# The output gate of the last FFN half applied to three blocks of weights instead of four blocks of sums

### What does this kernel compute?

```python
def residual_post_norm(x, y, gate, weight, gain, bias):
    return layer_norm(DN_ALPHA * x + weight * gate[:, None, :] * y, gain, bias)

def swiglu(h, w_in, w_out):
    gate, up = jnp.split(h @ w_in, 2, axis=-1)
    return (jax.nn.silu(gate) * up) @ w_out
...
    x = residual_post_norm(x, swiglu(modulate(x, m, 2), ffn2_w_in, ffn2_w_out), m[:, 8], FFN_HALF, ln_gain[2], ln_bias[2])
```

### What does the change do?

The three jobs of the last half get a multiplication by the gate, in place in `w_raw`, on VectorE, one job ahead of the split of the job before it. Their copies to `w_hi` on ScalarE and their subtractions wait for it through a new semaphore. In the last half `add_output` no longer multiplies the four blocks of sums; the other halves are as they were.

```diff
+def gated(i):
+
+    return i < len(JOBS) and JOBS[i][:4] == ("L2", "out", 1, 1)
...
                 act.wait_ge(s_loaded[i % 2], 32 * (i // 2) + 32)
                 if n:
                     act.wait_ge(s_done[s], n)
+                if gated(i):
+                    act.wait_ge(s_gated, JOBS[i][4] + 1)
...
                 dve.wait_ge(s_hi[s], n + 1)
+                if gated(i):
+                    dve.wait_ge(s_gated, JOBS[i][4] + 1)
...
+            def gate_weights(i):
+
+                if not gated(i):
+                    return
+                raw = weights(i)[0].rearrange("p (k c) -> p k c", c=W)
+                dve.wait_ge(s_loaded[i % 2], 32 * (i // 2) + 32)
+                dve.wait_ge(s_gate, GATE["lat", 2] + 1)
+                gate = gate_b[:, W:2 * W].unsqueeze(1).to_broadcast([P, raw.shape[1], W])
+                nc.vector.tensor_tensor(raw, raw, gate, ALU.mult).then_inc(s_gated, 1)
...
                 dve.wait_ge(s_gate, GATE[gate] + 1)
-                link(nc.vector.tensor_tensor(bank, bank, gate_b[:, half * W:(half + 1) * W], ALU.mult))
+                if key[:3] != ("L2", 1, 1):
+                    link(nc.vector.tensor_tensor(bank, bank, gate_b[:, half * W:(half + 1) * W], ALU.mult))
...
                             split_lo(i + 2)
+                            gate_weights(i + 3)
                             between(tag, b)
```

More of the change, by code:

```diff
@@ L533, in build @@
         s_m = sem("merged_ready")
+        s_gated = sem("last_half_weights_gated")
         s_se = sem("silu_exp_ready")
```

### Where does the old version spend its time?

The page is one execution under the profiler, slowest core; times in us unless marked ns, Lnnn a source line. Parts: engine busy times, 40 slices in busy tenths (PEclk is TensorE's granted clock), DMA queues, the critical chain, the costliest instruction groups (busy, mean ns, idle before and its releaser), DMA issues.

```text
span 1393.8 us, 17764 instructions
## 1 busy us (share of the span) xinstructions
PE 1343.0 (96%) x7333; PEld 1128.3 (81%) x7333; DVE 749.1 (54%) x1009; ACT 518.7 (37%) x716; POOL 86.5 (6%) x91
## 2 busy tenths in 40 slices
PE   6999999999999999999999999999889999999996
PEld 3777778888789999887887788887688888888885
DVE  6434325666655686545136778777744333433346
ACT  4425211222212545635235555555553221222220
POOL 3000000000000000000101121120000000000000
PEclk9999999999999999999999999999989999999998
DMA  9865455565554665453022112114225223433211
GB/s 299 261 181 162 138 170 166 162 183 174 174 181 121 177 184 154 159 173 121 22 76 61 46 47 61 47 46 151 61 61 151 83 83 110 102 91 110 87 61 60
DMA packets 199231, 172.89 MB, mean 124 GB/s; under 512 B 6426, under 2 KB 166760, under 8 KB 199152
## 3 DMA queue, kind: packets, MB, share of 16 engines
q1 hardware_dynamic: 188968, 133.82, 33.4%
q0 software_dynamic: 9984, 37.85, 8.2%
q10 hardware_dynamic: 200, 0.09, 0.0%
HBM read 169.65 MB, written 2.10 MB: 123 GB/s over the span
## 4 chain that ended last, share of the span: by engine, by line
PE 79%; DVE 9%; ACT 6%; issue 5%; DMA 1%; ACTq 0%; SPq 0%; DVEq 0%
PE ps L1761 24%; PE ps L1763 24%; PE ps L1762 24%; ACT w_hi L762 2%; DVE w_lo L1174 1%; ACT hfull L791 1%; DVE xl L1242 1%; PE ps L1787 1%; PE ps L2187 1%; PE ps L1797 1%; PE ps L1806 1%; DVE glu L1315 1%; DVE xl L1249 1%; PE ps L1987 1%; DMA w_raw<-ffn_w_in 0%
## 5 line engine op out<-in xcount | busy, mean ns | idle before, releaser
L1761 PE MATMUL ps<-h_hi,w_lo 128*128 128x512 f32 (+1 forms) x1120 | 394.3, 352 | 10.4 <-DVE h_lo L1235 5.6
L1762 PE MATMUL ps<-h_lo,w_hi 128*128 128x512 f32 (+1 forms) x1120 | 389.7, 348 | 0.0
L1763 PE MATMUL ps<-h_hi,w_hi 128*128 128x512 f32 (+1 forms) x1120 | 389.7, 348 | 0.0
L1174 DVE TENSOR_TENSOR w_lo<-w_raw,w_hi 128x2048 fp32r<-128x2048 f32 (+2 forms) x110 | 244.1, 2221 | 215.8 <-ACT w_hi L762 215.7
L762 ACT ACTIVATE w_hi<-w_raw 128x2048 fp32r<-128x2048 f32 (+2 forms) x110 | 203.9, 1854 | 354.6 <-PE ps L1763 337.4
L1761 PEld LDWEIGHTS ps<-h_hi,w_lo 128*128 128x128 f32 x1120 | 213.8, 191 | 42.4 <-issue 7.0
L1763 PEld LDWEIGHTS ps<-h_hi,w_hi 128*128 128x128 f32 x1120 | 213.7, 191 | 26.9
L1762 PEld LDWEIGHTS ps<-h_lo,w_hi 128*128 128x128 f32 x1120 | 213.8, 191 | 25.3
L1761 PE MATMUL ps<-h_hi,half_lo 128*128 128x512 f32 (+1 forms) x272 | 101.8, 374 | 2.1 <-issue 0.9
L1315 DVE TENSOR_TENSOR glu<-ps,glu 128x512 f32<-128x512 f32 (+1 forms) x66 | 39.4, 597 | 113.1 <-ACT glu L820 113.1
L1763 PE MATMUL ps<-h_hi,half_hi 128*128 128x512 f32 (+1 forms) x272 | 97.6, 359 | 0.0
(11 more groups left out here) (265 smaller groups left out, 1823.3 us busy)
## 6 DMA issues: line engine op xcount, KB each, us to landing
w_raw<-ffn_w_in SPq DMA_DIRECT2D x132, 512.0 KB, 5.2
ada_block<-w_ada POOLq DMA_DIRECT2D x34, 1024.0 KB, 5.8
w_raw<-ffn_w_out SPq DMA_DIRECT2D x60, 512.0 KB, 4.0
half_raw<-w_mix_in SPq DMA_DIRECT2D x48, 256.0 KB, 3.3
w_raw<-w_mix_in SPq DMA_DIRECT2D x8, 512.0 KB, 4.2
w_raw<-ffn_w_out SPq DMA_DIRECT2D x12, 256.0 KB, 4.1
w_raw<-w_mix_out SPq DMA_DIRECT2D x6, 512.0 KB, 5.6
xl<-x SPq DMA_DIRECT2D x4, 512.0 KB, 5.3
```

Of the source, the lines that this page charges most:

```text
L1174: nc.vector.tensor_tensor(lo, raw, hi.bitcast(F32), ALU.subtract).then_inc(s_lo[s], 1)
L1761: nc.tensor.matmul(dst, s_low, m_high, start=start, stop=False)
L1762: nc.tensor.matmul(dst, s_high, m_low, start=False, stop=False)
L1763: return nc.tensor.matmul(dst, s_high, m_high, start=False, stop=stop)
```

### How fast was the old version?

| what | value |
|---|---|
| median of the runs before | 1396.91 us (1396.23 to 1397.34) |
| the profiled execution, its own time | 1395.64 us |
| its span in the profile | 1393.8 us |
| PE (TensorE matmul) busy | 1343.0 us (96%) |
| DVE (VectorE) busy | 749.1 us (54%) |
| ACT (ScalarE) busy | 518.7 us (37%) |
| chain that ended last | PE 79%, DVE 9%, ACT 6%, issue 5% |

### What was expected?

TensorE was taken to bound the kernel almost everywhere, but VectorE alone its end. Four gate passes of 0.73 us removed there give 2.9 us, with the added multiplications hidden: 1396.91 - 2.9 = 1394.0 us, between 1393.3 and 1395.0.

### Did it help?

The kernel needs nearly the same time, 0.23% less.

| what | before | after |
|---|---|---|
| median of 15 runs each on the same chip | 1396.26 us (1394.54 to 1401.46) | 1393.69 us (1391.28 to 1395.89) |
| ratio after to before, 95% interval | | 0.9977 [0.9967, 0.9986] |
| span of the profiled execution | 1393.8 us | 1391.9 us |
| from VectorE's first pass over the first token tile of the last half to the end of the span | 24.07 us | 21.22 us |

The change makes the kernel faster by 0.23%, which is 3.2 us of 1396.26 (1.95 to 4.6 by the interval); the two medians alone differ by 2.57 us. The ratio compares all runs and not only the medians. The median before is now that of 15 runs, among them the three that gave 1396.91 us.

The account below looks back on a forecast made before the run.

Parts of the forecast that it names:

- VectorE alone sets the end, and a turn falls from 5.27 to 4.54 us: From 1369.73 us VectorE alone forms the chain; without the 0.73 us gate pass, each token tile takes 4.54 us.
- The sum, 4 x 0.73 = 2.9 us: Last half's four token tiles: one gate pass of 0.73 us less in each, 2.9 us in all, all on the path.
- TensorE completes the fourth tile just as VectorE comes to it, and a larger gain would not have been: Fourth token tile: VectorE reaches it at 1383.35 us, TensorE completes it at about 1383.3, so this limits the gain.
- The multiplications of weights are hidden, the third with some 2.6 us to spare: Ahead of the tail: two multiplications fall in VectorE's idle time; the third leaves some 2.6 us before TensorE's need.
- The third job's split: On VectorE behind the third multiplication of weights: forecast to end at about 1364.4 us, before TensorE's need at about 1367.0.
- The way to be slower, a multiplication that takes 12 us: Third job's weights: a 12 us multiplication makes them 7.0 us late, time 1401.0 us; chance of slower 0.02.
- The time, 1396.91 - 2.9 = 1394.0 us, between 1393.3 and 1395.0: Whole kernel: 1396.91 us before less the 2.9 us of gate passes gives 1394.0 us, between 1393.3 and 1395.0.
- which side of 0.2% (2.8 us): Whole kernel: the gain stands right on the 0.2% edge; chances faster 0.53, within 0.2% 0.45, slower 0.02.

### Why was the prediction right in its mechanism and too narrow in its range?

The main cause of the measured outcome: four gate passes of 0.73 us each lay on the chain of vector work that alone sets the end of this kernel, and they are gone. From the first complete token tile of the last half to the end of the span it took 24.07 us before and 21.22 us after, 2.85 us less. With the four passes put back and the gated weights kept, that stretch was 24.05 us and the time 1.0008 [1.0000, 1.0017] of that before; with neither passes nor gated weights it was 21.22 us and 0.9976 [0.9967, 0.9985], the change itself having 0.9977 [0.9967, 0.9986]. What failed in the forecast is the time that it started from, 1396.91 us, and the narrow range about it.

Point by point:

- *VectorE alone sets the end, and a turn falls from 5.27 to 4.54 us.* Right. The turn (VectorE's passes for one token tile) measured 4.53 us, the first three in an unbroken row.
- *The sum, 4 x 0.73 = 2.9 us.* Right in the trace to within 0.1: 2.85. The small rest is the wait of some 0.06 us for TensorE ahead of the fourth tile.
- *TensorE completes the fourth tile just as VectorE comes to it, and a larger gain would not have been.* Right for the work ahead of the fourth tile. Before, VectorE came to that tile 2.2 us after TensorE had completed it, which is the length of the three gate passes ahead of it. After the change the chain of waits goes through TensorE's last matmul (1384.02) to VectorE's turn at 1384.34. With one more pass of 0.72 us taken out of each of the four turns, the end of the kernel lost 0.80 us and not 2.9, and VectorE waited 0.69 and 1.69 us for TensorE ahead of the third and fourth tiles. But those 0.80 us show that a larger gain was to be had in the fourth tile's own turn, which nothing hides; there the forecast said too much.
- *The multiplications of weights are hidden, the third with some 2.6 us to spare.* Hidden they are: from VectorE's first gate pass of the half ahead of the last one to the first complete tile of the last half every kernel with one multiplication of each job or with none takes 24.48 us, and the 19.7 us ahead of that, in which the first two multiplications stand, are the same in all as well. The slack was mis-sized by 0.3 us. The third job's split ended where it was forecast, at 1364.3 on the time scale of the trace before (1365.26 in the changed kernel, whose trace lies 0.95 us later there), though the durations in the forecast add up to 1364.1 and not to the 1364.4 that it gives. With 4.65 us more work in front of the third job's split, TensorE came 2.36 us late, so 2.3 us are to spare. The estimate counted the 12 matmuls at their pace of 0.23 us (2.7 us); from the ready split to VectorE's first pass over the complete tile it takes 3.13 us, as the last matmul also has to end and VectorE to start (0.42 us from its start).
- *The way to be slower, a multiplication that takes 12 us.* It didn't come: 2.28 and 2.29 us for a full job, as long as a split.
- *The time, 1396.91 - 2.9 = 1394.0 us, between 1393.3 and 1395.0.* This is the step that failed. The mis-sized term is the time before: 1396.91 us was the median of three runs, which lay within 1.1 us of each other (1396.23 to 1397.34), and the median of fifteen is 1396.26, with runs from 1394.54 to 1401.46. By the ratio of all runs the time after is 0.9977 x 1396.26 = 1393.0 us, just below the range. Of the 1.0 us to the forecast 0.65 come from that start. The rest is the gain, 3.2 us by the ratio against 2.9. The interval of the gain (1.95 to 4.6 us) holds both figures, and the traces side with 2.9 (2.85). That the median of the changed kernel, 1393.69 us, lies inside the range is in part luck, for its single runs went from 1391.28 to 1395.89. The interval of the ratio alone, 0.9967 to 0.9986, is 2.7 us wide, and the forecast gave no reason for a range of 1.7 us. Nor could its sum of 2.9 us settle on which side of 0.2% (2.8 us) the gain would lie.

Where the scatter arises, the traces show in part. At VectorE's last pass over the last hidden tile (1325.58 us in the trace before), ahead of the first multiplication of weights and so behind the same instructions in all, the five other traces lie between -0.27 and +1.25 us of it. At ScalarE's second modulation of the first stage (36.41 us in the trace before) they lie between -0.29 and +0.94 us already, and behind the start of the mixer (651.67 us) between -0.07 and +1.28. What moves those two places stays open. One thing goes along with the time of a run: of 31 runs of the kernel before, the eight with a mean granted TensorE clock of 0.992 of full speed took 1394.96 to 1396.45 us, and the four with 0.988 or 0.989 took 1399.23 to 1401.36 us. Which of the two follows from the other, these runs do not show.

### What carries over to other kernels?

Look for the stretch at the very end in which another engine than the busy one sets the time: VectorE was busy for 54% of this span, but its last 20 us were unbroken, and each of four passes of 0.73 us there was worth its full length. Work on such a tail can be moved to an operand that is prepared earlier, if the preparing engine has idle time in front of the need; measure the slack (here 2.3 us) and see which engine takes over, since the gain ends where the next one bounds (here at once for all work ahead of the fourth tile, while work behind the other engine's last piece still counts in full). Ahead of a forecast of some tenths of a per cent, ask how far the runs of one kernel lie apart, and don't take three that happen to agree for the scatter.

### What did the runs show of the hardware beyond that?

A single-core program reaches the same place, behind the same instructions, at times that lie up to 1.5 us apart from execution to execution (1325.31 to 1326.83 us in six traces), and 31 runs of one kernel went from 1394.96 to 1401.36 us. In contrast the stretches that follow repeat to 0.02 us: 19.66 to 19.68 us in six traces, and then 24.48 us in five of the six, the sixth being the one where work was put in TensorE's way. For a change of 3 us the stretch in the trace is a far sharper measure than the time of the whole.
